# mLSTM block: each head's output projection moved into the following head, between that head's projections and their turning

## The chip, the cores and the metric

One NeuronCore of a Trainium2 chip runs the whole program. The metric is the device time of one execution in microseconds (us), as the median of several runs.

## The reference, cut to what matters

The program is one step of a two-layer network (an mLSTM layer, an attention layer, each followed by a convolutional feed-forward block) for a prompt of 1024 tokens and 8 single-token samples. The change touches the mLSTM layer alone:

```python
def mlstm_mixer(h, w_in, b_gates, g_head, w_out, state):
    proj = h @ w_in
    q, k, v, o, gates = jnp.split(proj, [qd, 2 * qd, 2 * qd + vd, 2 * qd + 2 * vd], axis=-1)
    ...
    hh, new_state = mlstm_chunkwise(q, k, v, log_i, log_f)   # samples: mlstm_recurrent
    hh = rms_norm(hh.transpose(0, 2, 1, 3), g_head)
    hh = hh.reshape(bsz, s, vd).astype(h.dtype) * jax.nn.sigmoid(o)
    return hh @ w_out, new_state

x = x + gt1 * mix          # in trunk: gt1 comes from c @ w_ada, as all six shifts, scales and gates do
```

There are 4 heads; a head has 128 columns of q, 128 of k, 256 of v and 256 of o. The sum `hh @ w_out` over the 1024 columns of hh is made head by head, 256 columns at a time, and each head's part is added to x. No head reads x, so these sums may come at any time before the next norm.

## The kernel before, in words

Activations lie as columns by tokens: 1032 tokens (1024 and 8 samples) in three pieces of 344. A weight unit is 1024x128 values, 512 KB. SyncE (SP) loads it into one of two raw buffers (`load_unit`, L540; it waits until the unit two before has been split), GpSimd (POOL) splits it into a head and a rest (`split_unit`, L548; it waits for the load, and for the fill after which its target buffer is free), and TensorE (PE) makes three products, head by head, head by rest, rest by head (`products`, L631, the matmuls of L635).

PE's results go to PSUM in numbered fills T; even and odd fills take turns in two slots, and `take` (L534) makes PE wait until the fill two before has been read out. One head of the mLSTM (`head`, L1162) has a weight unit for each projection and runs on PE in this order:

1. projections Q, K, V0, V1 (`pe_up`, 72 matmuls and more than 11 us each). Behind each of them stand the products of two "ada" units (`pe_ada_units`, L580): 512 KB pieces of `w_ada`, 12 for each head, which SP loads into two buffers of their own (`load_ada`, L570; a load waits until the piece two before has been used). PE can't pass them: K starts when Q's two pieces are multiplied.
2. turning: K and V are transposed, then scores (L1174 to L1188);
3. projection O0 with the chunk recurrence between its products (`beside_o0`), projection O1 with the samples' state between them (`beside_o1`);
4. the head's result `hs` is transposed (L1257, two fills, the first into the slot of the samples' fill, which VectorE (DVE) frees at L1437); DVE makes `of` from both (L1448), ScalarE (ACT) rounds it to `oh` (L1330), DVE makes the rest `ol` (L1456);
5. the output projection with two weight units W0 and W1 (`pe_down`, L671, 8 fills of 18 matmuls; it waits for `oh` and `ol` at L1261), each fill added to x by DVE (`dve_add_down`, L683).

Head 0 is written out, heads 1 to 3 are a loop on every engine. SP's queue is written by hand in `sp_mlstm` (L1001) and runs in order. In a turn of its loop it loads the units of Q and K and ada pieces 0 and 1 of the head, waits for `head_free` (DVE has issued the last of the head before, L1459), writes that head's states out (`head_outs`, four transfers, 1.15 MB), waits until they have landed, and loads the next head's row broadcasts and states (`head_loads`, 2 MB), and then, by turns, the other units and ada pieces.

Of the kernel before, what the change touches and what calls it, by code (L numbers as in the profile page):

```python
# [20 lines left out]
P = 128  # L21
# [27 lines left out]
U_FF0 = U_HEAD + HEADS * UPH  # L49
# [12 lines left out]
T_N1 = T_HEAD + HEADS * TPH  # L62
# [112 lines left out]
def program(nc, t, ctx):  # L175
# [63 lines left out]
    dm, p_ = R("decay", [P, NCK, P]), R("p_m", [P, SEQ])  # L239
    wk, qw = R("wk", [P, NCK, P]), R("qw", [P, SEQ])  # L240
    R.at = o_pair
    oh, ol = R("o_head", [P, 2, NT], F32R), R("o_rest", [P, 2, NT], F32R)
    o_hs = R.at
    hs = R("h_tokens", [P, NCK, DV + 1])
# [49 lines left out]
    R = Region(o_va)  # L294
    hi.append(R("w_hi3", [P, KT, P], F32R))
    lo.append(R("w_lo3", [P, KT, P], F32R))
    assert R.at <= o_bc
    TOP = LIMIT - 2 * 4 * KT * P
# [241 lines left out]
    def load_unit(u, i=0, per=0, n=KT):  # L540

        if not (isinstance(i, int) and u + i * per < 2):
            nc.sync.wait_ge(w_split, u - 1 + i * per)
        at = u + i * per
        nc.sync.dma_start(raw[u % 2][:, 0:n, :], t["w_units"][bass.ds(at, 1), :, 0:n, :]
                          .rearrange("a p k c -> p (a k) c")).then_inc(w_loaded[u % 2], 16)
# [124 lines left out]
    def pe_down(us, i, per, T, tper, tiles, tile_ready=None):  # L671

        nc.tensor.wait_ge(w_split, us[-1] + 1 + i * per)
# [321 lines left out]
    def head_fill(h):  # L995

        if isinstance(h, int) and h == 0:
            return lambda k: T_HEAD + k - (k < 3)
        return lambda k: T_HEAD + k

    def sp_mlstm(M):  # L1001
# [33 lines left out]
        def units(h, ks):  # L1035
            for k in ks:
                load_unit(U_HEAD + k, h, UPH)

        def ada(h, ks):
            for k in ks:  # L1040
                load_ada(4 * G_HEAD + k, h, 4 * GPH)

        def rest_of_head(h, ks):
            for k in ks:
                units(h, [k])
                ada(h, range(2 * k - 2, 2 * k))

        head_loads(0)
        rest_of_head(0, range(4, 7))
        units(0, [7])  # L1050
        with sp.Fori(1, HEADS) as h:
            units(h, range(2))
            ada(h, range(2))
            sp.wait_ge(head_free, h)
            head_outs(h - 1)
            sp.wait_ge(head_out, 64 * h)
            head_loads(h)
            rest_of_head(h, range(2, 7))
            units(h, [7])
# [4 lines left out]
    def pool_mlstm():  # L1064


        used = [T_HEAD + f for f in (11 - TPH, -1, 0, 1, 3, 2, 8, 9)]
        used0 = [None, T_GATES, head_fill(0)(0), head_fill(0)(1), head_fill(0)(3), head_fill(0)(2)] + used[6:]

        def units(h, ks, shift=0):  # L1070
            for k in ks:
                at = used0 if isinstance(h, int) and h + shift == 0 else used
                split_unit(U_HEAD + shift * UPH + k, h, UPH, at[k] + shift * TPH, TPH)
# [4 lines left out]
        units(0, range(2, UPH))  # L1078
        units(0, range(2), 1)
        with nc.gpsimd.Fori(1, HEADS - 1) as h:  # L1080
            units(h, range(2, UPH))
            units(h, range(2), 1)
        units(HEADS - 1, range(2, UPH))
# [64 lines left out]
    def pe_mlstm(M):  # L1148
# [13 lines left out]
        def head(h):  # L1162
            T = head_fill(h)
            for k in range(4):
                if k or not isinstance(h, int):
                    pe_up(U_HEAD + k, h, UPH, T(k), TPH, hnh, hnl)
# [7 lines left out]
            for k, src in ((4, kT[:, :]), (5, vT[:, 0, :]), (6, vT[:, 1, :])):  # L1174
                ev(pe, T(k - 3), h, TPH)
# [3 lines left out]
                if k == 6:  # L1179
                    for j in range(2):  # L1180
                        mm = pe.transpose(flat(T(6), P, 1024 + j * P)[0:NS], vT[:, j, SEQ:NT], ident[:, :])
# [3 lines left out]
            take(T(7), h, TPH)  # L1185
            for c in range(NCK):
                mm = pe.matmul(flat(T(7), P, c * P), ck(kT, c), ck(qT, c), start=True, stop=True)
# [4 lines left out]
            def chunk(c):  # L1192
                if c == 0:
                    for k in (4, 5, 6, 7):
                        ev(pe, T(k), h, TPH)
                    pe.wait_ge(qw_ready, 1 + h)
                    take(T(9), h, TPH)
                if c >= 2:
                    pe.wait_ge(h_free, c - 1 + 8 * h)
                H = flat(T(9), DV + 1, 512 * (c % 2))  # L1200
                pe.matmul(H, ck(p_, c), va[:, c, :], start=True, stop=False)
                pe.wait_ge(c_upd, 1 + c + 8 * h)
                pe.matmul(flat(T(9), DV + 1, 1024), wk[:, c, :], va[:, c, :], start=True, stop=True)\  # L1203
# [4 lines left out]
            def sample_rows(g):  # L1208
                pe.wait_ge(samp_dve, 1 + g + 5 * h)
                for b in range(4):  # L1210
                    bb = 4 * g + b
                    mm = pe.matmul(flat(T(11), DV, b * DV), ident[0:NS, bb:bb + 1].to_broadcast([NS, P]),  # L1212
# [13 lines left out]
            def sample_squares():  # L1226
                pe.wait_ge(samp_dve, 5 + 5 * h)
                for j in range(2):
                    mm = pe.matmul(flat(T(11), NS, 1024 + 64), ones[:, :], M["sq2"][:, j, :],
# [17 lines left out]
            pe_up(U_HEAD + 4, h, UPH, T(8), TPH, hnh, hnl, between=beside_o0)  # L1247
# [3 lines left out]
            pe_up(U_HEAD + 5, h, UPH, T(10), TPH, hnh, hnl, between=beside_o1)  # L1251
            pe_ada_units(G_HEAD + 2, range(2, 4), 6, h, GPH)
            pe.wait_ge(hs_ready, 1 + h)
            for j in range(2):
                take(T(13 - j), h, TPH)
                for c in range(NCK):
                    mm = pe.transpose(flat(T(13 - j), P, c * P), hs[:, c, j * P:(j + 1) * P], ident[:, :])  # L1257
                mm.then_inc(full, 1)
            pe_down([U_HEAD + 6, U_HEAD + 7], h, UPH, T(14), TPH,
                    [(M["oh"][:, j, :], M["ol"][:, j, :]) for j in range(2)],  # L1260
                    lambda j: pe.wait_ge(hho_ready, 1 + j + 2 * h))  # L1261
            pe_ada_turn(G_HEAD + 2, 6, h, GPH)

        head(0)
        with pe.Fori(1, HEADS) as h:
            head(h)

    def act_mlstm(M):
# [3 lines left out]
        def head(h):  # L1272
# [6 lines left out]

            evac(0, M["qT"][:, :], scale=float(P) ** -0.5)  # L1280
# [9 lines left out]
            fl(act, T(4), h, TPH)  # L1290
            for c in range(NCK):
                ins = act.activation(M["wk"][:, c, :], flat(T(4), P, c * P), ACT.Copy,
# [3 lines left out]
                else:  # L1296
                    ins.then_inc(free[T(4) % 2], 1)
# [9 lines left out]
            for c in range(NCK):  # L1307
                if c == NCK - 2:
                    evac(8, M["so"][:, 0, :], ACT.Sigmoid)
                if c < NCK - 1:  # L1310
                    act.wait_ge(h_full, c + 1 + 7 * h)
                else:
                    fl(act, T(9), h, TPH)

                A.link(act.activation(M["hs"][:, c, 0:DV], flat(T(9), DV, 512 * (c % 2)), ACT.Square,
                                      accum_out=M["hv"][:, 0, c:c + 1]))
                act.activation(M["hs"][:, c, :], flat(T(9), DV + 1, 512 * (c % 2)), ACT.Copy)\
# [8 lines left out]
            fl(act, T(11), h, TPH)  # L1326
            act.activation(c3(M["so"][:, 1, :]), slot(T(10)), ACT.Sigmoid).then_inc(free[T(10) % 2], 1)
            for j in range(2):
                act.wait_ge(of_ready, j + 1 + 2 * h)
                act.activation(M["oh"][:, j, :], M["of"][:, j, :], ACT.Copy).then_inc(oh_ready, 1)  # L1330
# [5 lines left out]
    def dve_mlstm(S, M):  # L1336
# [4 lines left out]
        def head(h):  # L1341
# [15 lines left out]
            ev(dve, T(0), h, TPH)  # L1357
# [22 lines left out]

            dve_ada(G_HEAD + 1, 7, h, GPH)
            for c in range(NCK):
# [4 lines left out]
                else:  # L1387
                    fl(dve, T(9), h, TPH)
                    dve.wait_ge(h_free, NCK + 8 * h)
                w = bc[:, 1, (c + 1) * P - 1:(c + 1) * P]  # L1390
                dve.scalar_tensor_tensor(caug[:, :], caug[:, :], w, flat(T(9), DV + 1, 1024),
                                         ALU.mult, ALU.add)\
                   .then_inc(c_upd if c < NCK - 1 else free[T(9) % 2], 1)

            dve.wait_ge(cs_scaled, 1 + h)
            for g in range(2):
                dve.wait_ge(samp_pe, 1 + g + 3 * h)
                for b in range(4):
                    bb = 4 * g + b
                    ins = dve.scalar_tensor_tensor(cs[:, bb, :], flat(T(11), DV, b * DV),  # L1400
# [24 lines left out]
            S.link(dve.tensor_copy(sd[:, 1, :], flat(T(11), NS, 1024)))  # L1425
# [3 lines left out]
            S.link(dve.tensor_tensor(sh[:, :, :], flat(T(11), 2 * NS, 1024 + NS)  # L1429
# [3 lines left out]
            fl(dve, T(10), h, TPH)  # L1433
            dve.tensor_scalar(M["sv"][:, 0, :], flat(T(11), NS, 1024 + 64), 1.0 / DV, EPS, ALU.mult, ALU.add)\
# [4 lines left out]
            ev(dve, T(11), h, TPH)  # L1439
            S.link(dve.tensor_tensor(sh[:, :, :], sh[:, :, :], sd[:, 1:2, :].to_broadcast([P, 2, NS]), ALU.mult))  # L1440
            S.link(dve.tensor_copy(M["ghl"][:, :], M["gh"][:, bass.ds(h, 1), :]))
            for j in range(2):
                of, T2 = M["of"], T(13 - j)
                ev(dve, T(8 + 2 * j), h, TPH)
                S.done(dve.scalar_tensor_tensor(of[:, j, SEQ:NT], sh[:, j, :], M["ghl"][:, j:j + 1],
                                                M["so"][:, j, SEQ:NT], ALU.mult, ALU.mult))
                fl(dve, T(12 + j), h, TPH)
# [10 lines left out]
            dve_ada_rows(G_HEAD + 2, 6, h, GPH)  # L1458
# [1184 lines left out]
```

## Time and profile before

| what | value |
|---|---|
| median of 3 runs | 3022.01 us (3016.15 to 3024.02) |
| profiled execution: span from the first to the last instruction | 3014.1 us |
| what lies around the span, against the three runs | 2.1 to 9.9 us |
| PE busy with matmuls | 2798.6 us, 93% of the span |
| DVE, ACT, POOL busy | 1454.6, 608.0, 1516.2 us |
| mean granted clock of TensorE | 0.962 of full speed |
| the mLSTM heads' part of the span | about 86 to 620 us |

The page gives no time of the profiled execution other than its span. A core's time is set by the chain of work that ended last; 87% of that chain is PE. Where PE is the chain, an idle time of PE in its timeline, or a stretch at half clock, is time of the kernel.

### The profile page before, as it was taken

What the parts mean: (1) busy time and instruction counts of PE and PEld (TensorE: products, weight loads), DVE (VectorE), ACT (ScalarE), POOL (GpSimd) and SP (SyncE); (2) the same over time, 40 slices, a digit from 0 to 9 for tenths busy, and PEclk for the clock granted to TensorE, in tenths of its full rate; (3) what the DMA queues carried; (4) which work ended last, traced back from release to release, by engine and by line L of the source; (5) the groups of instructions that cost most, each with busy time, mean ns of one, the idle gap of its engine ahead of it and who ended that gap; (6) DMA issues with size and microseconds to landing.
All of it is one profiled execution on the core that took longest, in us unless ns stands there. A gap on an engine that the chain in (4) does not pass through costs nothing.

```text
span 3014.1 us, 42732 instructions
## 1 busy us (share of the span) xinstructions
PE 2798.6 (93%) x16960; PEld 2530.7 (84%) x16960; DVE 1454.6 (48%) x2015; ACT 608.0 (20%) x773; POOL 1516.2 (50%) x1593
## 2 busy tenths in 40 slices
PE   5999999989999999999768999998879999999996
PEld 3888888879999999999656666666659999999996
DVE  3441423364444444444765565655345544444544
ACT  4312021340000000001532323232231010000002
POOL 3433333275555555554635646454126665655554
PEclk9999999999999999999878999999889999999998
DMA  5333323232222222221100000002411111111111
GB/s 213 113 100 112 94 97 112 67 107 81 80 77 70 70 77 70 70 77 42 54 22 25 18 15 25 10 23 67 126 57 50 49 49 47 44 49 47 43 42 66
DMA packets 93753, 199.90 MB, mean 66 GB/s; under 512 B 25210, under 2 KB 52218, under 8 KB 92830
## 3 DMA queue, kind: packets, MB, share of 16 engines
q1 hardware_dynamic: 91026, 196.27, 20.6%
q10 hardware_dynamic: 2640, 2.44, 0.3%
q8 instruction: 58, 0.95, 0.1%
q14 instruction: 29, 0.24, 0.0%
HBM read 188.07 MB, written 10.61 MB: 66 GB/s over the span
## 4 chain that ended last, share of the span: by engine, by line
PE 87%; DVE 5%; SPq 2%; ACT 2%; issue 1%; POOL 1%; DMA 1%; POOLq 0%; DVEq 0%; ACTq 0%
PE ps L635 70%; PE ps L1809 4%; PE ps L1830 3%; PE ps L594 1%; PE ps L1782 1%; PE ps L1761 1%; PE ps L616 1%; SPq L2062 1%; SPq L2065 1%; DVE k_rest L1990 1%; DVE neg_max L2013 1%; SPq L2063 1%; PE ps L1727 1%; PE ps L1212 1%; PE ps L1203 0%
## 5 line engine op out<-in xcount | busy, mean ns | idle before, releaser
L555 POOL TENSOR_TENSOR w_hi<-w_raw,ones 128x256 fp32r<-128x256 f32 x684 | 518.0, 790 | 1054.0 <-PE ps L635 945.6
L560 POOL TENSOR_TENSOR w_lo<-w_raw,w_hi 128x256 fp32r<-128x256 f32 x684 | 623.1, 941 | 13.4
L635 PE MATMUL ps<-hn_head_f,w_hi 128*128 128x344 f32 x2112 | 451.2, 322 | 15.7 <-DVE hn_rest_f L800 15.7
L635 PE MATMUL ps<-hn_rest_f,w_hi 128*128 128x344 f32 x2112 | 449.1, 321 | 0.0
L635 PE MATMUL ps<-hn_head_f,w_lo 128*128 128x344 f32 x2112 | 447.7, 320 | 0.0
L635 PEld LDWEIGHTS ps<-hn_head_f,w_hi 128*128 128x128 f32 x2112 | 355.5, 189 | 26.8 <-issue 26.7
L635 PEld LDWEIGHTS ps<-hn_rest_f,w_hi 128*128 128x128 f32 x2112 | 357.5, 189 | 0.0
L635 PEld LDWEIGHTS ps<-hn_head_f,w_lo 128*128 128x128 f32 x2112 | 354.2, 189 | 0.0
L690 DVE SCALAR_TENSOR_TENSOR x<-ps,mod,x 128x688 f32<-128x688 f32 x208 | 194.3, 934 | 310.1 <-PE ps L635 310.1
L635 PE MATMUL ps<-h_head,w_hi 128*128 128x344 f32 x1056 | 225.1, 322 | 7.5 <-DVE h_rest L929 7.5
L635 PE MATMUL ps<-h_head,w_lo 128*128 128x344 f32 x1056 | 225.3, 322 | 0.0
L635 PE MATMUL ps<-h_rest,w_hi 128*128 128x344 f32 x1056 | 223.4, 320 | 0.0
L908 DVE TENSOR_SCALAR norm_buf_f<-a_ext,conv_w_now 128x1024 f32<-128x1024 f32 x44 | 43.4, 987 | 354.1 <-ACT a_ext L979 346.1
L1567 POOL TENSOR_TENSOR p_first<-p_first,p_later 128x896 f32<-128x896 f32 (+6 forms) x112 | 143.0, 1277 | 99.4 <-PE ps L1830 60.5
L635 PEld LDWEIGHTS ps<-h_head,w_hi 128*128 128x128 f32 x1056 | 177.7, 189 | 16.5 <-issue 8.4
L635 PEld LDWEIGHTS ps<-h_rest,w_hi 128*128 128x128 f32 x1056 | 178.4, 190 | 0.0
L635 PEld LDWEIGHTS ps<-h_head,w_lo 128*128 128x128 f32 x1056 | 177.4, 189 | 0.0
L986 ACT ACTIVATE h_head<-h_tmp 128x1032 fp32r<-128x1032 f32 x44 | 46.9, 1066 | 589.5 <-PE ps L635 504.6
L635 PE MATMUL ps<-hn_head_m,w_hi 128*128 128x344 f32 x600 | 139.4, 342 | 14.7 <-DVE hn_rest_m L800 9.5
L2013 DVE TENSOR_REDUCE neg_max<-ps 128x1 f32<-128x1024 f32 (+7 forms) x128 | 92.1, 753 | 83.5 <-PE ps L1784 81.9
L635 PE MATMUL ps<-hn_head_m,w_lo 128*128 128x344 f32 x600 | 130.7, 327 | 0.0
L635 PE MATMUL ps<-hn_rest_m,w_hi 128*128 128x344 f32 x600 | 130.6, 327 | 0.0
(416 smaller groups left out, 4428.4 us busy)
## 6 DMA issues: line engine op xcount, KB each, us to landing
w_raw<-in_w_units SPq DMA_DIRECT2D x187, 512.0 KB, 3.5
ada_raw<-in_ada_units SPq DMA_DIRECT2D x96, 512.0 KB, 4.3
ada_raw_start<-in_ada_units SPq DMA_DIRECT2D x16, 512.0 KB, 14.5
x<-in_x SPq DMA_DIRECT2D x8, 516.0 KB, 6.5
row_bcast<-row_scratch SPq DMA_DIRECT2D x4, 1032.0 KB, 6.0
out_y<-y_tiles SPq DMA_DIRECT2D x8, 516.0 KB, 3.0
state_s<-in_state_C SPq DMA_DIRECT2D x4, 1024.0 KB, 8.0
out_C_sample<-state_s SPq DMA_DIRECT2D x4, 1024.0 KB, 9.3
```

The lines of the kernel that those rows point to most:

```text
L555: ins = pool.tensor_tensor(hi[s][:, k:k + 2, :], raw[u % 2][:, k:k + 2, :], ones[:, :].unsqueeze(1).to_broadcast([P, 2, P]), ALU.mult)
L560: ins = pool.tensor_tensor(lo[s][:, k:k + 2, :], raw[u % 2][:, k:k + 2, :], hi[s][:, k:k + 2, :].bitcast(F32), ALU.subtract)
L594: mm = nc.tensor.matmul(ps[q:q + 32, bank, :], sc[:, kt * NC9:kt * NC9 + 32], w[:, 4 * k:4 * k + 4, :].rearrange("p q c -> p (q c)"), star ...
L616: mm = pe.matmul(ps[:, bank, k * NC9:(k + 1) * NC9], ada_rows[g >= G_FF - 1][:, bank - 6, k * P:(k + 1) * P], sel[:, :], start=True, stop= ...
L635: mm = nc.tensor.matmul(out(c), w, v[:, a:b], start=(first and p_ == 0), stop=(last and p_ == 2))
L690: dve.scalar_tensor_tensor(x[:, m, 0:2 * CH].rearrange("p (c n) -> p c n", n=CH), v[:, 0:2, :], g, x[:, m, 0:2 * CH].rearrange("p (c n) -> ...
L908: S_dve.done(dve.tensor_scalar(cv[:, 0:SEQ], a[:, 2:2 + SEQ], w(2), w(3), ALU.mult, ALU.add))
L986: act.activation(F["hh"][:, f, :], F["htmp"][:, f, :], ACT.Copy).then_inc(hh_ready, 1)
L1567: pool.tensor_tensor(p0[:, j * P:SEQ], p0[:, j * P:SEQ], probabilities(N, h, j), ALU.add)\
L1809: pe.matmul(ring_slot(step, n, c), a[e][r, tk], b[e][r, q0 + c:q0 + c + n], start=(p_ == 0), stop=(p_ == 2 and c > 0))
L1830: mm = pe.matmul(ps[HALF[half], 6 + e, (t0 // 2) * P:512], N["v"][:, j, c:c + 64], tiles[:, t0 - j::2, :], start=(j == 0), stop=(j == NCK ...
L2013: dve.tensor_reduce(N["nm"][:, h % 2, qt:qt + 1], ring_slot(step, (qt + 1) * P), AX.X, ALU.max, negate=True).then_inc(ring_free[F % 3], 1)
```

## The change

The output projection of head h-1 now runs in head h, behind Q, K, V0, V1 and their ada pieces, and ahead of the turning; the last head's runs behind the loop. In the loop a head has 8 units in the order Q, K, W1, V0, V1, W0, O0, O1, where W1 and W0 are those of the head before. The numbers of units, fills and weight buffers follow: Q's split weights have a new buffer over `decay` and `qw`; `oh` lies over `hs` and `ol` over `p_m` and `wk`. On DVE the ada copy `dve_ada_rows(G_HEAD + 2)` moves ahead of the samples' last steps, and `dve_add_down` stands ahead of the copies into `va`. SP's queue has another order.

```diff
     def ring(u):
-        if u < U_FF0:
-            return [0, 1, 0, 1, 0, 0, 1, 0, 3][0 if u == U_GATES else 1 + (u - U_HEAD) % UPH]
-        return (u - U_FF0) % 3
+        if u < U_LOOP + UPH:
+            return [0, 1, 0, 1, 0, 0, 1][u]
+        if u < U_LAST:
+            return [4, 0, 3, 1, 0, 1, 0, 1][(u - U_LOOP) % UPH]
+        return [0, 3][u - U_LAST] if u < U_FF0 else (u - U_FF0) % 3
...
         head_loads(0)
-        rest_of_head(0, range(4, 7))
-        units(0, [7])
+        for k in range(2):
+            load_unit(U_HEAD + 4 + k)
+            ada(0, 3 + k)
         with sp.Fori(1, HEADS) as h:
-            units(h, range(2))
-            ada(h, range(2))
+            unit(h, UQ)
+            for k in range(2):
+                load_ada(4 * G_HEAD - 2 + k, h, 4 * GPH)
+            unit(h, UK)
+            unit(h, UW1)
             sp.wait_ge(head_free, h)
             head_outs(h - 1)
+            unit(h, UV0)
             sp.wait_ge(head_out, 64 * h)
             head_loads(h)
-            rest_of_head(h, range(2, 7))
-            units(h, [7])
+            ada(h, 0)
+            for j, k in enumerate((UV1, UW0, UO0, UO1)):
+                unit(h, k)
+                ada(h, 1 + j)
...
+        used = {UQ: K_CHUNK - TPH, UK: K_O0 - TPH, UW1: K_CHUNK - TPH, UV0: K_O1 - TPH, UV1: 1, UW0: 2, UO0: 3,
+                UO1: K_DOWN + KT - 1}
+        with nc.gpsimd.Fori(1, HEADS) as h:
+            for k in range(UPH):
+                split_unit(U_LOOP + k, h, UPH, T_LOOP + used[k], TPH)
...
+            if not isinstance(h, int):
+                o_down([U_LOOP + UW0, U_LOOP + UW1], h, UPH, T(K_DOWN), TPH)
...
-            pe_down([U_HEAD + 6, U_HEAD + 7], h, UPH, T(14), TPH,
-                    [(M["oh"][:, j, :], M["ol"][:, j, :]) for j in range(2)],
-                    lambda j: pe.wait_ge(hho_ready, 1 + j + 2 * h))
             pe_ada_turn(G_HEAD + 2, 6, h, GPH)
+
+        def o_down(us, h, per, T, tper):
+
+            pe_down(us, h, per, T, tper, [(M["oh"][:, j, :], M["ol"][:, j, :]) for j in range(2)],
+                    lambda j: pe.wait_ge(hho_ready, j - 1 + 2 * h))
 
         head(0)
         with pe.Fori(1, HEADS) as h:
             head(h)
+        o_down([U_LAST, U_LAST + 1], HEADS, 0, T_LAST, 0)
...
+            if not isinstance(h, int):
+                dve_add_down(T(K_DOWN), h, TPH, GT1, M["tmp"])
+            S.done(dve.memset(M["va"][:, :, DV:DV + 1], 1.0))
...
                .then_inc(samp_var, 1)
+            dve_ada_rows(G_HEAD + 2, 6, h, GPH)
             dve.wait_ge(samp_dev, 1 + h)
-            dve.reciprocal(sd[:, 1, :], M["sv"][:, 1, :]).then_inc(free[T(11) % 2], 1)
+            dve.reciprocal(sd[:, 1, :], M["sv"][:, 1, :]).then_inc(free[T(K_SAMP) % 2], 1)
...
-            dve_ada_rows(G_HEAD + 2, 6, h, GPH)
             dve.sem_inc(head_free, 1)
-            dve.wait_ge(a_free, G_HEAD + 2 + h * GPH)
-            dve_add_down(T(14), h, TPH, GT1, M["tmp"])
             dve_ada(G_HEAD + 2, 6, h, GPH)
+            dve.wait_ge(a_free, G_HEAD + GPH + h * GPH)
```

SP's queue before, inside the loop, from the first ada load of a turn (`ada_raw` are the ada pieces' two buffers, `w_raw` the weight units'):

```order
L574 DMA ada_raw_56<-in_ada_units 128x1024
L574 ISA [waits a_used]
L574 DMA ada_raw_57<-in_ada_units 128x1024
L1026 ISA [waits head_free]
L1026 DMA out_C_prompt<-state_p 128x256
...
L1018 ISA [waits head_out]
L1018 DMA row_bcast<-row_scratch 128x2064
...
L1020 DMA state_s<-in_state_C 128x8x256
...
L545 ISA [waits w_split]
L545 DMA w_raw_51<-in_w_units 128x1024
```

These two ada loads are pieces 0 and 1 of the head, and stand ahead of the wait for `head_free`. The same stretch of SP's queue with the change:

```order
L1047 ISA [waits head_free]
L1047 DMA out_C_prompt<-state_p 128x256
...
L558 DMA w_raw_50<-in_w_units 128x1024
...
L1039 ISA [waits head_out]
L1039 DMA row_bcast<-row_scratch 128x2064
...
L1041 DMA state_s<-in_state_C 128x8x256
...
L589 ISA [waits a_used]
L589 DMA ada_raw_56<-in_ada_units 128x1024
L589 ISA [waits a_used]
L589 DMA ada_raw_57<-in_ada_units 128x1024
```

Pieces 0 and 1 now stand behind the wait for `head_free`, the outputs, V0's unit, the wait for `head_out` and the head's loads.

PE at the end of head 0 with the change (`ident,h_tokens` are the two transposed fills of `hs`, `ada_select` the turn of an ada row, `silu_c` the ada products; Q's weights are `w_hi_119`, K's `w_hi_52`):

```order
L1287 MATMUL ps<-ident,h_tokens 128x128 [waits free0,hs_ready]
...
L1287 MATMUL ps<-ident,h_tokens 128x128 [waits free1]
...
L631 MATMUL ps<-ada_select,ada_rows_m 128x9 [waits a_rows]
...
L650 MATMUL ps<-hn_head_m,w_hi_119 128x344 [waits free1]
...
L609 MATMUL ps<-ada_raw_56,silu_c 32x512 [waits a_loaded0]
...
L609 MATMUL ps<-ada_raw_57,silu_c 32x512 [waits a_loaded1]
...
L650 MATMUL ps<-hn_head_m,w_hi_52 128x344 [waits free0]
```

Before, the 48 groups of matmuls on `o_head` and `o_rest` stood between the transposes and the ada turn; now the ada turn and Q follow the transposes at once.

## Rows read from the trace of the kernel before

**Rows 1.** Page, first lines: the span.
```profile
span 3014.1 us, 42732 instructions
```

**Rows 2.** Waits of PE, 0 to 1000 us: who released it, us in total, times, longest.
```profile
PE ps L635 <- DVE o_rest L1456: 16.5, 4, 4.3
```

**Rows 3.** Timeline of PE, ends of heads 0 and 1: start us, us, what [idle before].
```profile
181.31 1.07 PE L594 MATMUL ps<-ada_raw,silu_c 128*32 128x512 f32 x8
182.30 1.97 PE L1257 MATMUL ps<-ident,h_tokens 128*128 128x128 f32 x16
188.40 1.20 PE L635 MATMUL ps<-o_head,w_hi 128*128 128x344 f32 x3 [4.13 <-DVE o_rest L1456]
...
193.53 0.64 PE L635 MATMUL ps<-o_head,w_hi 128*128 128x344 f32 x3
...
213.34 0.95 PE L616 MATMUL ps<-ada_select,ada_rows_m 128*128 128x9 f32 x8
214.15 0.71 PE L635 MATMUL ps<-hn_head_m,w_hi 128*128 128x344 f32 x3
...
318.93 1.96 PE L1257 MATMUL ps<-ident,h_tokens 128*128 128x128 f32 x16
...
350.82 0.71 PE L635 MATMUL ps<-hn_head_m,w_hi 128*128 128x344 f32 x3
```

**Rows 4.** Stretches: from:to, length, PE, PEld, DVE, ACT, POOL busy, PEclk, DMA share, GB/s.
```profile
265.10:272.70 7.60, 5.64 (x54) 5.37 (x50) 3.92 (x5) 6.96 (x18) 7.44 (x12) 1.00 0.60 207
182.30:188.40 6.10, 1.97 (x20) 1.76 (x17) 4.62 (x5) 2.48 (x3) 4.79 (x7) 0.84 0.50 173
188.40:193.00 4.60, 4.60 (x16) 4.60 (x17) 1.60 (x2) 0.00 (x0) 0.00 (x0) 0.50 1.23 168
```

**Rows 5.** Timeline of DVE, ends of heads 0 and 1.
```profile
180.34 0.20 DVE L1437 RECIPROCAL s_den<-s_var 128x8 f32<-128x8 f32 x1 [0.27 <-ACT s_var L1325]
...
185.06 1.27 DVE L1448 SCALAR_TENSOR_TENSOR norm_buf_m<-ps,g_head_now,norm_buf_m 128x1024 f32<-128x1024 f32 x1
...
189.32 0.68 DVE L610 COPY ada_rows_m<-ps 128x512 f32<-128x512 f32 x1
...
322.33 1.27 DVE L1448 SCALAR_TENSOR_TENSOR norm_buf_m<-ps,g_head_now,norm_buf_m 128x1024 f32<-128x1024 f32 x1
```

**Rows 6.** Timeline of PE, K in head 1.
```profile
226.68 0.74 PE L635 MATMUL ps<-hn_head_m,w_hi 128*128 128x344 f32 x3
```

**Rows 7.** Timeline of SP's queue, turns 1 and 2 of the loop.
```profile
182.96 0.87 SPq L574 DMA_DIRECT2D ada_raw<-in_ada_units  x2
187.76 0.37 SPq L1026 DMA_DIRECT2D out_C_prompt<-state_p  x1
...
199.02 0.35 SPq L1018 DMA_DIRECT2D row_bcast<-row_scratch  x1
...
200.10 0.38 SPq L1020 DMA_DIRECT2D state_s<-in_state_C  x1
...
201.30 0.46 SPq L545 DMA_DIRECT2D w_raw<-in_w_units  x1
...
325.19 0.36 SPq L1026 DMA_DIRECT2D out_C_prompt<-state_p  x1
...
338.90 0.42 SPq L545 DMA_DIRECT2D w_raw<-in_w_units  x1
```

**Rows 8.** DMA issues at 200.1, 201.3 and 338.9 us: KB, us from issue to landing.
```profile
state_s<-in_state_C SPq DMA_DIRECT2D x1, 1024.0 KB, 7.9
...
w_raw<-in_w_units SPq DMA_DIRECT2D x1, 512.0 KB, 9.0
...
w_raw<-in_w_units SPq DMA_DIRECT2D x1, 512.0 KB, 8.3
```

**Rows 9.** Timeline of PE, restart after the first norm.
```profile
54.52 1.20 PE L635 MATMUL ps<-hn_head_m,w_hi 128*128 128x344 f32 x3 [9.46 <-DVE hn_rest_m L800]
...
59.82 0.81 PE L635 MATMUL ps<-hn_head_m,w_hi 128*128 128x344 f32 x3
```

More of the change, by code:

```diff
@@ L48 @@
 U_HEAD, UPH = 1, 8
-U_FF0 = U_HEAD + HEADS * UPH
+U_LOOP = U_HEAD - 2
+UQ, UK, UW1, UV0, UV1, UW0, UO0, UO1 = range(UPH)
+U_LAST = U_LOOP + HEADS * UPH
+U_FF0 = U_LAST + 2
 FF_UNITS = 3 * NF
@@ L238, in program @@
     o_pair = R.at
[L239 to L242, printed above, removed]
+    dm, qw = R("decay", [P, NCK, P]), R("qw", [P, SEQ])
+    o_late = R.at
+    p_, wk = R("p_m", [P, SEQ]), R("wk", [P, NCK, P])
+    R.at = o_late
+    ol = R("o_rest", [P, 2, NT], F32R)
+    R.at = o_pair + 16512
     o_hs = R.at
+    oh = Region(o_hs)("o_head", [P, 2, NT], F32R)
     hs = R("h_tokens", [P, NCK, DV + 1])
@@ L995, in head_fill, with head_unit @@
     def head_fill(h):
-        if isinstance(h, int) and h == 0:
-            return lambda k: T_HEAD + k - (k < 3)
-        return lambda k: T_HEAD + k
+        if isinstance(h, int):
+            return lambda k: T_HEAD + k - (k < 3) if k < K_DOWN else T_LOOP + k
+        return lambda k: T_LOOP + k
+    def head_unit(h, k):
+        if isinstance(h, int):
+            return U_HEAD + {UQ: 0, UK: 1, UV0: 2, UV1: 3, UO0: 4, UO1: 5}[k], 0
+        return U_LOOP + k, UPH
     def sp_mlstm(M):
@@ L1064, in pool_mlstm @@
     def pool_mlstm():
[L1067 to L1073, printed above, removed]
         split_unit(0, 0, 0, None, 0)
@@ L1077, in pool_mlstm @@
         split_unit(U_HEAD + 1, 0, 0, T_GATES, 0)
[L1078 to L1083, printed above, removed]
+        first = head_fill(0)
+        for u, k in ((2, 0), (3, 1), (4, 3), (5, 2)):
+            split_unit(U_HEAD + u, 0, 0, first(k), 0)
+        used = {UQ: K_CHUNK - TPH, UK: K_O0 - TPH, UW1: K_CHUNK - TPH, UV0: K_O1 - TPH, UV1: 1, UW0: 2, UO0: 3,
[3 more added lines that the diff above has]
+                split_unit(U_LOOP + k, h, UPH, T_LOOP + used[k], TPH)
+        split_unit(U_LAST, 0, 0, T_LAST - TPH + K_O0, 0)
+        split_unit(U_LAST + 1, 0, 0, T_LAST - TPH + K_CHUNK, 0)
     def gate_rows(S, M):
@@ L1163, in head @@
             T = head_fill(h)
-            for k in range(4):
+            for k, unit in enumerate((UQ, UK, UV0, UV1)):
                 if k or not isinstance(h, int):
-                    pe_up(U_HEAD + k, h, UPH, T(k), TPH, hnh, hnl)
+                    u, per = head_unit(h, unit)
+                    pe_up(u, h, per, T(k), TPH, hnh, hnl)
                 if isinstance(h, int) and k == 2:
@@ L1178, in head @@
                     mm = pe.transpose(flat(T(k), P, c * P), ck(src, c), ident[:, :])
-                if k == 6:
+                if n == 2:
                     for j in range(2):
-                        mm = pe.transpose(flat(T(6), P, 1024 + j * P)[0:NS], vT[:, j, SEQ:NT], ident[:, :])
+                        mm = pe.transpose(flat(T(k), P, 1024 + j * P)[0:NS], vT[:, j, SEQ:NT], ident[:, :])
                 mm.then_inc(full, 1)
             ev(pe, T(0), h, TPH)
-            take(T(7), h, TPH)
+            take(T(K_QK), h, TPH)
             for c in range(NCK):
-                mm = pe.matmul(flat(T(7), P, c * P), ck(kT, c), ck(qT, c), start=True, stop=True)
+                mm = pe.matmul(flat(T(K_QK), P, c * P), ck(kT, c), ck(qT, c), start=True, stop=True)
             mm.then_inc(full, 1)
@@ L1193, in chunk @@
                 if c == 0:
-                    for k in (4, 5, 6, 7):
+                    for k in range(K_TURN, K_QK + 1):
                         ev(pe, T(k), h, TPH)
                     pe.wait_ge(qw_ready, 1 + h)
-                    take(T(9), h, TPH)
+                    take(T(K_CHUNK), h, TPH)
                 if c >= 2:
                     pe.wait_ge(h_free, c - 1 + 8 * h)
-                H = flat(T(9), DV + 1, 512 * (c % 2))
+                H = flat(T(K_CHUNK), DV + 1, 512 * (c % 2))
                 pe.matmul(H, ck(p_, c), va[:, c, :], start=True, stop=False)
                 pe.wait_ge(c_upd, 1 + c + 8 * h)
-                pe.matmul(flat(T(9), DV + 1, 1024), wk[:, c, :], va[:, c, :], start=True, stop=True)\
+                pe.matmul(flat(T(K_CHUNK), DV + 1, 1024), wk[:, c, :], va[:, c, :], start=True, stop=True)\
                   .then_inc(c_full, 1)
@@ L1239, in beside_o1 @@
                     if kt == 0:
-                        take(T(11), h, TPH)
+                        take(T(K_SAMP), h, TPH)
                     sample_rows(kt // 2)
@@ L1296, in head @@
                 else:
-                    ins.then_inc(free[T(4) % 2], 1)
+                    ins.then_inc(free[T(K_TURN) % 2], 1)
             act.wait_ge(head_loaded, 64 + 64 * h)
@@ L1308, in head @@
                 if c == NCK - 2:
-                    evac(8, M["so"][:, 0, :], ACT.Sigmoid)
+                    evac(K_O0, M["so"][:, 0, :], ACT.Sigmoid)
                 if c < NCK - 1:
@@ L1325, in head @@
             act.activation(M["sv"][:, 1, :], M["sv"][:, 0, :], ACT.Sqrt).then_inc(samp_dev, 1)
-            fl(act, T(11), h, TPH)
-            act.activation(c3(M["so"][:, 1, :]), slot(T(10)), ACT.Sigmoid).then_inc(free[T(10) % 2], 1)
+            fl(act, T(K_SAMP), h, TPH)
+            act.activation(c3(M["so"][:, 1, :]), slot(T(K_O1)), ACT.Sigmoid).then_inc(free[T(K_O1) % 2], 1)
             for j in range(2):
                 act.wait_ge(of_ready, j + 1 + 2 * h)
+                if j == 0:
+                    fl(act, T(K_HS + 1), h, TPH)
                 act.activation(M["oh"][:, j, :], M["of"][:, j, :], ACT.Copy).then_inc(oh_ready, 1)
```

113 lines of the change are left out of this document (63 added, 50 removed).

## The prediction

> **What bounds the kernel now.** I read the page first: one core, a span of 3014.1 us [rows 1], with PE nearly all of the chain that ended last. So PE's idle time and its stretches at half clock are what the change can win or lose. The list of PE's waits then says what the change is aimed at: in the heads PE waits four times, once for each head, for DVE to finish `ol` at L1456, 16.5 us in all [rows 2]. PE's timeline shows one such place: the two transposed fills of `hs` start at 182.30, then PE idles 4.13 us until the output projection starts at 188.40 [rows 3]. The reader is to see a second loss right behind it. By the granted clock PE then runs at 0.50, the lower of its two levels, 1.2 instead of 2.4 GHz [rows 4]: the first 6 groups of three matmuls take 5.13 us (188.40 to 193.53), the other 42 take 19.81 us (193.53 to 213.34), 0.472 each [rows 3]. At full speed those 6 would take 2.83, so the restart costs 2.3 us.
>
> Last I read SP's queue and the landing of its transfers, since the change rewrites that queue. Ada pieces 0 and 1 of head 1 are issued at 182.96, ahead of the outputs at 187.76 [rows 7], and PE multiplies them right behind Q with no idle time, so that K starts at 226.68 [rows 6].
>
> **Part 1: what the move gives.** Three of the four output projections (heads 0 to 2) no longer stand behind the wait for `ol`. From the transposes to the next head's Q it is now 31.85 us in the first (182.30 to 214.15) and 31.89 in the second (318.93 to 350.82) [rows 3]; I take the third like the second. The projection itself stays, 48 groups of 0.472 us, 22.65 us in another place, where its operands are long there. What is left between the transposes and Q with the change:
>
> - DVE's ada copy of 0.68 us now stands ahead of the reciprocal (0.20) that frees the slot of the first transposes [rows 5]. The copy waits for the ada products that end at 182.38 (181.31 and 1.07) [rows 3]. So the transposes start 1.15 us later (182.38, 0.68, 0.20 and an estimated 0.2 of signals make 183.45).
> - Q's slot is that of the second transposed fill, free when DVE's second L1448 ends: at 186.33 in head 0, 4.03 behind the transposes' start; at 323.60 in head 1, 4.67 behind it [rows 3, 5]. With 0.15 us for the signal Q starts 5.33 or 5.97 us after the old start of the transposes. The ada turn of 0.8 us lies inside this wait.
>
> So 31.85 becomes 5.33 and 22.65, a gain of 3.87; 31.89 becomes 28.62, a gain of 3.27, twice. That is 10.4 us if the clock stays up. Whether it falls in the new, shorter gap no row shows. In the turning of head 1, where PE is busy 5.64 of 7.60 us, it stayed at 1.00; at the end of head 0, busy 1.97 of 6.10 us, it fell [rows 4]. The new gap, some 2.8 us of work in 5.3, lies between them; I take half a fall, 1.0 us each, with 0 and 2.3 as ends: gain 7.4 us.
>
> The Trainium skill (TensorE: Matmul & The Clock Gate, PE-mode transpose) says that transposes do not count as busy PE in the way that other matmuls do; by it the clock would fall in all three gaps, the gain would be 3.5 us, and the time below 4 us longer. The turning, which is transposes for half of its work and kept its clock, does not bear this out fully; the fall at the end of head 0 agrees with it.
>
> The last head's projection keeps its wait, and its transposes come 1.15 us later: 1.15 us lost. At the new place I cost the projection at nothing beyond its 22.65 us: W0 is split while V1 runs, W1 long before, and DVE adds a fill while PE makes the next. The transposes behind it wait for ACT's copies of K as they do now. Memset, reordered DVE operations and renumbered buffers lie under PE's four projections.
>
> **Part 2: what the new queue costs.** This decides. Pieces 0 and 1 of heads 1 to 3 now stand behind `head_free`, the outputs, V0's unit, the wait for `head_out` and the head's loads. And Q, K and V, which lay some 25 us behind `head_free`, now start before it. PE cannot pass the ada products behind Q. Step by step, from Q's start:
>
> - `head_free`: the outputs are issued 1.43 us behind the end of the second L1448 in turn 1 (187.76 against 186.33), 1.59 in turn 2 (325.19 against 323.60) [rows 5, 7]; so 1.28 and 1.44 behind Q's start.
> - From there to the head's loads: 11.26 us, the time that the outputs need to land (187.76 to 199.02) [rows 7]. The next load behind the head's loads, today V0's unit, is issued at 201.30 and needs 9.0 us, since 2 MB stand ahead of it; in turn 2 it is issued at 338.90 and needs 8.3 [rows 7, 8]. It lands 22.54 and 22.01 us behind the outputs' issue. Piece 0 now has exactly this place, and the same 512 KB.
> - Piece 1 lands later: by at least the 0.4 us between the two issues (0.87 for both) [rows 7], by at most the 2.3 that V0's unit lands behind `state_s` (210.3 against 208.0) [rows 7, 8]. The data of a queue move one behind the other here, so I take 1.9.
> - Its own products take half of 1.07 us [rows 3], 0.5.
>
> K can start 26.2 us behind Q in head 1, 25.85 in the others. Today it starts 12.53 us behind Q (214.15 to 226.68) [rows 3, 6]. So PE idles 13.7 and twice 13.3 us: 40.3 us. Then it restarts. After an idle time of 9.46 us its first 6 groups took 5.30 us, 54.52 to 59.82 [rows 9], 2.47 over full speed; with the 2.3 above I take 2.4 each, 7.2 us in all, and nothing as the other end.
>
> V0's unit, now ahead of `head_out`, can push the head's loads by up to 2.3 us; I take nothing, since it waits out the outputs' landing, and keep 2.3 as an end. Later ada pieces are loaded a whole projection ahead, as today. POOL has one more unit to split between the chunks and Q, and Q's comes first: its split is done before Q starts.
>
> **Sum.** 40.3 + 7.2 − 7.4 + 1.15 = +41.3 us, a span of 3055.4 for 3014.1. Against the median of the runs, 7.9 us above that span, 3022.0 becomes 3063. The ends: lowest, piece 1 at 0.4 us (−4.5), no restart (−7.2) and no fall (−3.0): +26.6, 3048.6. Highest, V0 pushes (+6.9), piece 1 at 2.3 (+1.2), a full fall (+3.9): +53.3, 3075.3.
>
> **The rivals.**
> - *The ada pieces do not hold PE, and the kernel is not slower.* This needs pieces 0 and 1 to land within 11.5 us of Q's start, some 10 us behind `head_free`, where the rows give 24. For it speaks only that an ada load alone lands quickly and that the outputs could land sooner with other traffic around; against it, that the wait for `head_out` alone took 11.26 us. Time: −7.4 and +1.15 give 3015.8, at full clock 3012.8. Chance 0.07, about evenly faster and same.
> - *Half hidden.* The outputs land in 4 to 5 us, since the queue is emptier ahead of Q: three stalls of 7 us and their restarts, 3 × 9.4 − 6.3 = +21.9, 3044. Both turns read here gave 11 to 12 us, so 0.07.
> - *V0's unit pushes the head's loads.* The upper end of the transfers, +6.9: 3070. For it: one queue, and the outputs occupy it until V0's turn. Chance 0.16.
> - *The move does not do what it says: Q takes over the wait.* Q waits for DVE as the projection did, with the clock falling each time, and gives nothing: +7.4, 3071. Chance 0.1.
>
> **How the numbers follow.** The forecast has 0.6. It is 3063, with 3048 to 3076 as its own range. The range 3044 to 3078 takes in the half-hidden case and some scatter of the runs. 0.3% of this kernel, 9 us, is about what a measurement can tell from no change: faster is under 3013, slower over 3031. Faster 0.04, same 0.05, slower 0.91.
>
> **What would show it.** In PE's waits after: three waits for a DMA into `ada_raw`, 13 us each, between Q and K of heads 1 to 3, and a granted clock of 0.50 in K's first 5 us; in SP's queue the ada loads some 15 us behind `head_free`. The wait for `o_rest` should remain once, behind the loop, and a wait of 1 to 2 us for L1448 should stand ahead of Q. I am wrong if K follows Q at 12.5 us, or if a new wait stands at V0, at the moved projection or in the turning.

## The result, and the profile after

The changed kernel takes 3060.54 us (median of 4 runs, 3058.84 to 3063.91), the kernel before 3019.08 us in the runs beside it; the ratio is 1.0143, with a 95% interval of 1.0131 to 1.0155. That is 41.5 us more; the two spans, 3056.7 and 3014.1, differ by 42.6. In every run whose span is on record the time lies 1.8 to 2.2 us above the span.

PE's waits from 0 to 1000 us of the changed kernel (us in total, times, longest):

```profile
PE ps L609 <- DMA ada_raw<-in_ada_units: 31.2, 5, 12.0
...
PE ps L650 <- issue: 5.1, 2, 2.6
PE ps L650 <- DVE norm_buf_m L1490: 4.8, 3, 1.9
...
PE ps L1287 <- DVE s_den L1479: 3.9, 4, 1.0
...
PE ps L650 <- DVE o_rest L1498: 3.2, 1, 3.2
PE ps L1205 <- ACT wk L1328: 3.2, 4, 1.5
...
PE ps L1205 <- DVE x_samples_add L711: 2.1, 3, 0.7
```

The wait for the rest of `o` that stood there four times, 16.5 us [rows 2], is left once, behind the loop. Two small waits of DVE's making have come (for Q's slot and for the first transposes' slot), and one large one: a DMA into `ada_raw`, 27.4 of the 31.2 us between Q and K of heads 1 to 3. A small wait has come in the turning too (L1205), for DVE's last add of the moved projection. Still the turning's waits are 5.3 us in all, where before they were:

```profile
PE ps L1178 <- ACT wk L1292: 7.3, 4, 2.0
```

PE's timeline has the place of the large wait, here at the end of head 0 and in heads 1 and 2:

```profile
178.34 1.06 PE L609 MATMUL ps<-ada_raw,silu_c 128*32 128x512 f32 x8
180.45 1.94 PE L1287 MATMUL ps<-ident,h_tokens 128*128 128x128 f32 x16 [1.04 <-DVE s_den L1479]
182.22 0.96 PE L631 MATMUL ps<-ada_select,ada_rows_m 128*128 128x9 f32 x8
184.49 1.05 PE L650 MATMUL ps<-hn_head_m,w_hi 128*128 128x344 f32 x3 [1.31 <-DVE norm_buf_m L1490]
...
209.64 3.20 PE L609 MATMUL ps<-ada_raw,silu_c 128*32 128x512 f32 x8 [12.00 <-DMA ada_raw<-in_ada_units]
212.77 1.23 PE L650 MATMUL ps<-hn_head_m,w_hi 128*128 128x344 f32 x3
...
329.41 1.97 PE L1287 MATMUL ps<-ident,h_tokens 128*128 128x128 f32 x16 [0.95 <-DVE s_den L1479]
...
333.80 0.42 PE L650 MATMUL ps<-hn_head_m,w_hi 128*128 128x344 f32 x1 [1.63 <-DVE norm_buf_m L1490]
336.85 0.94 PE L650 MATMUL ps<-hn_head_m,w_hi 128*128 128x344 f32 x2 [2.63 <-issue]
...
358.28 3.20 PE L609 MATMUL ps<-ada_raw,silu_c 128*32 128x512 f32 x8 [7.80 <-DMA ada_raw<-in_ada_units]
361.41 1.09 PE L650 MATMUL ps<-hn_head_m,w_hi 128*128 128x344 f32 x3
```

The reader is to see two things. Q now starts 4.0 to 4.7 us behind the transposes (4.65 in head 3), where some 32 us, the projection among them, lay before [rows 3]. And K starts 28.28 us behind Q in head 1 (184.49 to 212.77) and 27.61 in head 2, where it was 12.53 [rows 3, 6]. SP's queue in head 1's turn shows why:

```profile
185.86 0.38 SPq L1047 DMA_DIRECT2D out_C_prompt<-state_p  x1
...
188.17 1.03 SPq L558 DMA_DIRECT2D w_raw<-in_w_units  x1
198.37 0.35 SPq L1039 DMA_DIRECT2D row_bcast<-row_scratch  x1
...
200.63 1.02 SPq L589 DMA_DIRECT2D ada_raw<-in_ada_units  x2
```

The ada pieces are issued 14.8 us behind the outputs and 16.1 us behind Q's start. Before, they were issued ahead of the outputs, at 182.96 against 187.76 [rows 7].

The granted clock in five stretches of the changed kernel (the columns of [rows 4]): the start of Q and of K in head 1, Q in head 2 behind its stop, and the stage of projection O1 in heads 1 and 2, which holds the same work in both:

```profile
184.40:188.20 3.80, 3.71 (x14) 3.71 (x15) 2.52 (x4) 1.07 (x1) 0.00 (x0) 0.55 0.20 63
212.70:215.50 2.80, 2.80 (x12) 2.73 (x11) 0.00 (x0) 0.00 (x0) 0.00 (x0) 0.51 0.92 243
...
336.85:340.50 3.65, 3.65 (x13) 3.65 (x14) 0.00 (x0) 0.00 (x0) 0.00 (x0) 0.50 1.48 151
...
307.40:327.40 20.00, 19.94 (x118) 18.49 (x118) 10.94 (x23) 2.35 (x5) 17.32 (x22) 0.91 0.13 48
455.20:479.90 24.70, 24.64 (x121) 23.18 (x122) 9.89 (x23) 2.38 (x5) 17.19 (x22) 0.72 0.10 37
```

### The profile page after: what moved, and what is told of

It reads as the page before. It is cut to its first block, busy times and chain, and to the rows that moved or that the text cites. A ratio compares the mean times of both kernels' runs of the same rounds, so it can differ in the third digit from the quotient of the medians.

```text
span 3056.7 us, 42750 instructions
## 1 busy us (share of the span) xinstructions
PE 2812.3 (92%) x16960; PEld 2536.1 (83%) x16960; DVE 1451.7 (47%) x2015; ACT 608.3 (20%) x773; POOL 1517.1 (50%) x1593
## 4 chain that ended last, share of the span: by engine, by line
PE 83%; DVE 6%; DMA 3%; SPq 3%; ACT 2%; issue 1%; POOL 1%; POOLq 0%; DVEq 0%; ACTq 0%
PE ps L650 66%; PE ps L1850 4%; PE ps L1871 3%; PE ps L609 2%; DMA out_n_sample<-n_s 1%; PE ps L1823 1%; DMA ada_raw<-in_ada_units 1%; PE ps L1802 1%; PE ps L631 1%; SPq L2106 1%; DVE neg_max L2054 1%; SPq L2103 1%; DVE k_rest L2031 1%; SPq L2104 1%; PE ps L1768 1%
## 5 line engine op out<-in xcount | busy, mean ns | idle before, releaser
L650 PEld LDWEIGHTS ps<-h_head,w_hi 128*128 128x128 f32 x1056 | 177.9, 189 | 16.5 <-issue 8.4
L650 PEld LDWEIGHTS ps<-hn_head_m,w_hi 128*128 128x128 f32 x600 | 107.5, 202 | 41.3 <-issue 28.6
```

Of the source, the lines that this page charges most:

```text
L650: mm = nc.tensor.matmul(out(c), w, v[:, a:b], start=(first and p_ == 0), stop=(last and p_ == 2))
```

## The experiments

All times are medians beside runs of the kernel before on the same chip (3017.3 us in the first four, 3017.2 in the last four). A ratio is to the kernel before, with its 95% interval; where the intervals of two versions overlap, the difference of their medians is not clear of noise.

**ada_early: the first pair loaded where it was.** In SP's loop:

```diff
             unit(h, UW1)
+            ada(h, 0)
             sp.wait_ge(head_free, h)
...
             head_loads(h)
-            ada(h, 0)
```

> The change with one edit in SP's queue: ada pieces 0 and 1 of a head are loaded behind W1's unit, ahead of the wait for head_free, as before the change. Theory A (the place in the queue makes the whole wait between Q and K; in the changed kernel Q to K takes 28.3, 27.6 and 27.8 us for 12.5 before): the waits for ada_raw in heads 1 to 3 go. But what lay hidden under them comes to the path: Q's first groups at half clock (1.6 to 2 us each) and a stop of 2.6 us inside Q in heads 2 and 3 that the profile puts down to issue. Q to K 14.1, 17.2, 17.2 us, in all -37.7: 3023 us, no gain over the kernel before. Theory B (those two are not real costs of the move but follow from the long wait): Q to K 12.5, 3013 us, faster than before by 0.2 to 0.3%. Theory C (the transfers are simply too much for that stretch, wherever they are queued): waits of 5 us or more stay, over 3035 us.

Measured: 3029.73 us, ratio 1.0038 (1.0023 to 1.0053). That is 12.4 us over the kernel before, where the change is 41.5 over it: 29 us hang on the place of these two pieces, which is the main cause. But the kernel is still slower than before, and than theory A had it. Its waits, two places of its PE timeline, and the clock in Q of head 1:

```profile
PE ps L650 <- issue: 12.3, 4, 3.5
...
PE ps L609 <- DMA ada_raw<-in_ada_units: 6.8, 2, 3.7
```

```profile
190.25 0.74 PE L650 MATMUL ps<-hn_head_m,w_hi 128*128 128x344 f32 x3 [1.30 <-DVE norm_buf_m L1490]
201.80 1.07 PE L609 MATMUL ps<-ada_raw,silu_c 128*32 128x512 f32 x8
...
217.53 3.17 PE L609 MATMUL ps<-ada_raw,silu_c 128*32 128x512 f32 x8 [3.12 <-DMA ada_raw<-in_ada_units]
...
335.66 0.42 PE L650 MATMUL ps<-hn_head_m,w_hi 128*128 128x344 f32 x1 [3.35 <-issue]
338.86 0.94 PE L650 MATMUL ps<-hn_head_m,w_hi 128*128 128x344 f32 x2 [2.79 <-issue]
```

```profile
190.25:201.80 11.55, 11.55 (x72) 11.34 (x72) 2.48 (x3) 1.07 (x1) 0.00 (x0) 1.00 0.91 87
```

There is no wait behind Q (190.25 to 201.80, 11.55 us). One of 3.12 us has come behind K, for pieces 2 and 3, which still stand behind the head's loads. In heads 2 and 3 PE stands for 6 us each at the start of Q with nothing that the profile shows to wait for ("issue"); DVE's release of Q's slot, 1.3 us in head 1, lies within them. Theory A had only 2.6 us of that in each, and not the wait behind K. And O1's stage, which theory A left as it was, took 7.2 us more in the four heads than in the changed kernel (last section).

**ada_early_unroll: PE's heads 1 to 3 written out.**

```diff
-        with pe.Fori(1, HEADS) as h:
+        for h in range(1, HEADS):
             head(h)
```

(with the tests for head 0 in `head`, `head_fill` and `head_unit` changed to match.)

> As ada_early, and on PE alone heads 1 to 3 written out one behind the other instead of a loop. Theory A (the 2.6 us stops in Q of heads 2 and 3 come from the jump back to the start of PE's loop, which now falls where PE waits and has no matmuls queued): both stops go, 5 us less than ada_early, 3018 us. Rival (the stop is the fetch of new code or a register wait, whatever the form): no less than ada_early, 3023 us, or more, since more code is fetched, with a stop in head 1 too.

Measured: 3026.15 us, ratio 1.0032 (1.0023 to 1.0042). The stops are gone from the list of waits; head 2's Q starts without one:

```profile
328.20 0.71 PE L650 MATMUL ps<-hn_head_m,w_hi 128*128 128x344 f32 x3 [1.54 <-DVE norm_buf_m L1490]
328.76 0.63 PE L650 MATMUL ps<-hn_rest_m,w_hi 128*128 128x344 f32 x3
```

The medians differ by 3.6 us, where 5 or more were expected, and their intervals overlap, so the gain is not clear of noise. Q and K come earlier, and the wait for pieces 2 and 3 grows to 2.24, 1.67 and 5.66 us in the three heads (3.12 us in one before). So part of what the stops gave went into the next late pair.

**before_ada_late: the late place in the kernel before.**

```diff
             units(h, range(2))
-            ada(h, range(2))
             sp.wait_ge(head_free, h)
...
             head_loads(h)
+            ada(h, range(2))
             rest_of_head(h, range(2, 7))
```

> The kernel before the change with the ada pieces 0 and 1 moved behind the head's loads, as the change has them. Theory A (the late place costs only because Q now starts ahead of head_free): there Q starts 26 us behind the outputs and its ada products stand 38 us behind them, the pieces land some 24 us behind them, so no wait: 3019 us, within 0.3% of before. Theory C (the place costs in itself): waits for ada_raw appear, 3030 us or more.

Measured: 3015.78 us, ratio 0.9992 (0.9983 to 1.0001): no difference, and in the heads no wait for `ada_raw`. The same late place costs nothing there and 29 us in the changed kernel. It is the pair of edits that costs, Q ahead of `head_free` and the pieces behind it.

**v0_late: V0's unit out of the way of the outputs.**

```diff
             head_outs(h - 1)
-            unit(h, UV0)
             sp.wait_ge(head_out, 64 * h)
             head_loads(h)
             ada(h, 0)
+            unit(h, UV0)
```

> The change with V0's unit loaded behind the head's loads and the ada pieces, instead of ahead of the wait for head_out. In the changed kernel the outputs need 12.5 us from issue to the head's loads, 1.3 more than before the change. Theory A (V0's 512 KB share the queue with the outputs and make the difference): back to 11.2 us, Q to K 1.3 us shorter in three heads, 3056.5 us. Rival (the outputs are slower for another reason, as PE and POOL reading the same memory): no difference, 3060.5 us.

Measured: 3065.41 us, ratio 1.0153 (1.0135 to 1.0171), not shorter than the changed kernel. In its SP queue the outputs are issued and the head's loads follow at:

```profile
189.68 0.37 SPq L1047 DMA_DIRECT2D out_C_prompt<-state_p  x1
...
202.39 0.35 SPq L1039 DMA_DIRECT2D row_bcast<-row_scratch  x1
...
341.49 0.36 SPq L1047 DMA_DIRECT2D out_C_prompt<-state_p  x1
...
355.93 0.35 SPq L1039 DMA_DIRECT2D row_bcast<-row_scratch  x1
```

12.7 and 14.4 us, without V0's unit between. Theory A falls, by these rows and not by the time: O1's stage took 7.2 us more here than in the changed kernel (last section), so the time alone would not tell. The outputs took 12.4 us in before_ada_late too, where PE's order is the old one:

```profile
191.41 0.37 SPq L1026 DMA_DIRECT2D out_C_prompt<-state_p  x1
...
203.79 0.35 SPq L1018 DMA_DIRECT2D row_bcast<-row_scratch  x1
```

In before_unroll (below), whose queue is that of the kernel before, they took 12.6 us in the same turn. So the 11.3 us of [rows 7] was at the short end of what these transfers take from run to run. What sets it stays open.

**ada_two_early, and the same written out.** The second pair, too, ahead of the wait for the outputs (cut to what differs from ada_early):

```diff
             unit(h, UV0)
+            ada(h, 1)
             sp.wait_ge(head_out, 64 * h)
             head_loads(h)
             for j, k in enumerate((UV1, UW0, UO0, UO1)):
                 unit(h, k)
-                ada(h, 1 + j)
+                if j:
+                    ada(h, 1 + j)
```

> As ada_early, and the next pair (ada pieces 2 and 3, needed behind K) loaded behind V0's unit, ahead of the wait for head_out, instead of behind the head's loads. With PE's loop kept. ada_early showed one wait of 3.1 us for that pair in head 1. Theory A (the second pair has the same fault as the first, half hidden): no wait for ada_raw in heads 1 to 3, about 5 us less than ada_early's 3030: 3025 us, and the rest of the loss is the two stops at PE's loop. Rival (the pair now disturbs the outputs and the head's loads): DVE's start of the head or a weight unit becomes late, no gain, 3030 us.

Measured: 3027.71 us, ratio 1.0031 (1.0021 to 1.0041): 2 us less than ada_early, where 5 were expected, and not clear of noise. The waits for `ada_raw` in the heads are gone. The stops at PE's loop are not:

```profile
PE ps L650 <- issue: 12.2, 4, 3.5
```

> As ada_two_early, with heads 1 to 3 written out on PE. ada_early_unroll had no stops at the loop but waits for the second pair of 2.2, 1.7 and 5.7 us, 9.6 in all, and their restarts. Theory A: those go, 3026 less 10 to 13: 3013 to 3016 us, at or just below the kernel before. Rival (written out, PE fetches more code, which competes with the transfers): waits of 2 to 5 us turn up in other places, 3022 us or more.

Measured: 3015.04 us, ratio 0.9987 (0.9978 to 0.9996). With both pairs in time, writing out PE's heads is worth 12.7 us (3027.7 to 3015.0), where the medians showed 3.6 with the second pair late; this time the intervals are far apart. By the lists the 12.2 us of "issue" go and 3.2 us of waits for Q's slot, which lay inside them, come back (1.3 to 4.5):

```profile
PE ps L650 <- DVE norm_buf_m L1492: 4.5, 3, 1.5
```

The two profiled spans differ by 13.6 us. From the start of the transposes to the end of Q in heads 1 to 3 it was 60.4 us with the loop and is 50.3 written out, 10.1 less: 9.0 of waits and 1.1 of clock. Another 3.1 lie in O1's stage, by the clock; whether that part has to do with the loop no run shows.

**before_unroll: the same in the kernel before.** Only PE's loop is written out.

> The kernel before, with heads 1 to 3 written out on PE. Theory A (the jump back costs 2.6 us only where PE waits at the loop's start; here 23 us of queued matmuls hide it): same as before, 3017 to 3020 us. Rival (the jump costs here too, out of sight): 5 us faster.

Measured: 3017.09 us, ratio 0.9995 (0.9986 to 1.0005). Nothing. In these two pairs of runs the jump back costs where PE's loop begins with a wait, and not where the loop's end is 25 us of matmuls without a wait. What PE does in the stop (a fetch of code, or something else at the jump) no run shows.

**ada_two_early_unroll_swap: and the transposes' slot freed first.**

```diff
-            dve_ada_rows(G_HEAD + 2, 6, h, GPH)
             dve.wait_ge(samp_dev, 1 + h)
             dve.reciprocal(sd[:, 1, :], M["sv"][:, 1, :]).then_inc(free[T(K_SAMP) % 2], 1)
+            dve_ada_rows(G_HEAD + 2, 6, h, GPH)
```

> As ada_two_early_unroll, and on DVE the ada copy goes behind the reciprocal that frees the slot of the first transposes. Theory: the wait of 1.04 us of PE ahead of the transposes goes in all four heads, while DVE makes the copy under them and is 0.2 to 0.3 us late for its next operation: 3 us less, 3010 to 3013 us, below the kernel before by 0.1 to 0.3%. Rival (the copy delays DVE's of by its full 0.7 us and Q takes over that wait): 1 us or nothing.

Measured: 3012.49 us, ratio 0.9982 (0.9971 to 0.9993), 2.6 us below the version without it, as forecast; but the two intervals overlap, and O1's stage was 5.6 us shorter in this profile than in the other, so the time alone does not show the gain. Of its PE waits, two lines:

```profile
PE ps L650 <- DVE norm_buf_m L1492: 5.4, 3, 1.9
...
PE ps L650 <- DVE o_rest L1500: 3.6, 1, 3.6
```

The four waits ahead of the transposes (4.2 us) have gone from the list; Q's wait grew from 4.5 to 5.4 us and the last projection's from 3.2 to 3.6, so the waits are 2.9 us less. This is the fastest version, ahead of the kernel before by 0.18%, less than the 0.3% that the prediction took as what a measurement can tell from no change.

## Why the prediction was right

It said 3063 us, +41.3, by one mechanism; measured are 3060.5, +41.5, by that mechanism: without the late ada pieces 29 us go, and where only their place was moved, in the kernel before, nothing is lost. That the total came within 0.2 us is luck, as the terms show. The 7.9 us between span and median that it added are not what lies around a span (2 us), but spread between runs; the difference of the two kernels does not use them. The steps, against the two traces:

- **Q's start.** 5.33 and twice 5.97 us behind the old start of the transposes were forecast. Measured: 1.04 and 4.04, 5.08 us, in head 1; 0.95 and 4.39, 5.34, in head 2; 5.60 in head 3. Right to 0.6 us, down to the copy of 0.7 us that delays the transposes. With the projection at 22.81 us in its new place the three moves give 10.7 us, for 10.4 forecast without the clock.
- **The clock in the new gap.** Half a fall was assumed. In the changed kernel Q of head 1 starts at a granted clock of 0.55, and head 2's runs at 0.50 behind its stop, as the rule of the Trainium skill (TensorE: Matmul & The Clock Gate, PE-mode transpose) would have it. In ada_early head 1's Q follows the same transposes and took 11.55 us at 1.00. In ada_two_early_unroll the three heads' Q took 13.04, 11.53 and 13.06 us. So the clock falls there often and not always, and the rule alone does not decide it. In the changed kernel the fall cost nothing, since Q ended long before the ada pieces came: the 3.0 us that the sum charged for it were no loss there.
- **The wait behind Q.** Forecast was K 26.2 us behind Q in head 1; measured 28.28. The outputs needed 12.5 us for 11.26, and from piece 0's arrival to K it took 3.13 us for 2.4. From the head's loads to piece 0 it was 11.27 us (198.37 to 209.64), as the 2.28 and 9.0 had it. The whole came out 5.8 us larger over three heads: 28.28, 27.61 and 27.76 are 46.1 us over three times the old 12.53, for the 40.3 of the sum.
- **K's restart** was mis-sized: 2.4 us each. In head 1 the clock was at half for three groups, 212.77 to 215.48, 1.3 us lost, and K up to its ada pieces took 12.73 us (212.77 to 225.50) for 11.54 before (226.68 to 238.22). In heads 2 and 3 it took 11.89 and 12.23. Over three heads that is 2.2 us for 7.2.
- **The turning** was to stay as it was, and a new wait in it was named as a sign of being wrong. The new wait is there (2.1 us in all), but the old one fell by more: from the first transpose to the ada turn it takes 6.30 us for 6.83, 1.6 us less over three heads.
- **Not in the sum:** the stops inside Q at PE's loop, 2.6 us in heads 2 and 3. They lay under the ada wait. So did the shorter waits of DMA there (7.80 us for 12.00): K's start is set by the landing, and whatever delays Q only shortens the wait.
- **O1's stage** was left at no change. By the clock it took 24.6 us in head 2 of the changed kernel (0.72) and 19.9 in head 1 (0.91). Over the four heads it is 85.1 us for 79.8 before, 5.3 more.
- **The last head** was to lose 1.15 us; it lost 1.2.

Added up, the heads take 43 us more: 46.1, 2.2, 5.3, 1.2 and some 0.5 in head 0, less 10.7 and 1.6. So the total is as near as it is because terms too small (the transfers by 5.8, O1's stage by 5.3) and too large (the restart by 5.0, the fall in Q by 3.0, the turning by 1.6) cancel; the mechanism, its place and its size to within 6 us a term stood. The rival "Q takes over the wait" did not come: Q's own wait is 1.3 to 1.9 us. The rival "V0's unit pushes" forecast longer transfers, and they were longer, but v0_late shows that V0's unit was not the reason.

The first rival, no wait at all, the other runs price. Without the ada waits the changed kernel still takes 10.5 us more than the kernel before as long as PE's loop begins at Q (3027.7 for 3017.2), and 2 us less where the heads are written out (3015.0). The rival's 3013 to 3016 left the loop out. That the version written out lies among them is luck too: against the profile of the kernel before, the three moves give 10.9 us there and the fall in Q takes 3.0, both close to the forecast, but O1's stage, which no part of the sum had, takes 12.4.

## What to carry to other kernels

When a step is moved earlier on the bounding engine, list what the engine's next instructions need from each DMA queue, and what in that queue stands ahead of it: a load behind a "free" semaphore is harmless only while the work that needs it lies far behind that semaphore. A loop's jump back cost nothing here where 25 us of matmuls stood at the loop's end, and some 10 us in two turns where the loop began with a wait: look at what stands at the jump when work is moved across it. A gain of waits removed should be counted after the next late thing, not before it: here it was a second pair of loads, the jump, and the clock.

## What the runs showed that was not expected

- PE's loop: where the loop began behind a wait, PE stood twice for some 3 us a turn at Q's start under "issue", 12 us in two turns, of which some 3 are the wait for Q's slot. In the kernel before writing the heads out changed nothing (0.9995), here it gave 12.7 us.
- O1's stage holds the same matmuls in every head and every version, and PE has next to no idle time in it (0.4 us at most). From its first samples' products to its ada products it took, by the granted clock, 18.4 to 24.6 us. The four heads of the kernel before, and of ada_two_early_unroll:

```profile
159.83:181.31 21.48, 21.48 (x118) 20.03 (x118) 8.76 (x27) 2.33 (x5) 5.60 (x8) 0.84 0.18 60
297.96:317.93 19.97, 19.97 (x118) 18.51 (x118) 8.64 (x27) 2.30 (x5) 5.62 (x8) 0.91 0.23 70
434.64:454.60 19.96, 19.96 (x118) 18.50 (x118) 8.65 (x27) 2.29 (x5) 5.61 (x8) 0.91 0.23 72
570.75:589.15 18.40, 18.40 (x118) 16.94 (x118) 8.64 (x27) 2.29 (x5) 5.61 (x8) 1.00 0.05 22
```

```profile
159.50:182.54 23.04, 23.04 (x117) 21.57 (x118) 10.02 (x23) 2.34 (x5) 17.21 (x22) 0.78 0.10 38
296.26:320.85 24.59, 24.59 (x117) 23.12 (x117) 9.99 (x23) 2.37 (x5) 17.23 (x22) 0.72 0.11 39
433.19:454.68 21.49, 21.49 (x117) 20.03 (x118) 10.72 (x23) 2.38 (x5) 17.25 (x22) 0.84 0.13 45
568.56:591.61 23.05, 23.05 (x117) 21.43 (x117) 7.98 (x23) 2.36 (x5) 5.58 (x9) 0.78 0.00 0
```

  In sum over the four heads it is 79.8, 81.4 and 81.4 us in the three profiles with the old order of work (before, before_unroll, before_ada_late), and 84.5 to 95.3 us in all seven with the moved projection: 85.1 in the changed kernel, 92.3 in ada_early and in v0_late, 84.5 in ada_early_unroll, 95.3 in ada_two_early, 92.2 and 86.6 in its two written-out versions. So the new order comes with a longer O1 stage, and that is the largest loss left in the version with both pairs in time and the heads written out. What in the new order does it no experiment tells; nor does any tell which clock a single head gets.
- Outputs of 1.15 MB took from 11.1 to 14.8 us until the head's loads could follow, where nothing else stood between, with no edit of the queue that explains it: in turn 1, 11.26 us in the kernel before and 12.61 in before_unroll, with the same queue.
